# Attention pairs from heads in different 64-partition halves, with scores in two shared or alternating PSUM banks

### What does this kernel compute?

```python
def masked_softmax(s, mask):
    s = jnp.where(mask, s, NEG_INF)
    m = jnp.max(s, axis=-1, keepdims=True)
    p = jnp.where(mask, jnp.exp(s - m), 0.0)
    return p / jnp.maximum(jnp.sum(p, axis=-1, keepdims=True), TINY)

s_w = jnp.einsum('bqgjd,bkgd->bgjqk', qrc, kw).astype(jnp.float32) * scale
p_w = masked_softmax(s_w, m_w)
o_w = jnp.einsum('bgjqk,bkgd->bqgjd', p_w.astype(vw.dtype), vw)
```

### Which lines change?

The pairs of NSA and of the first layer are now heads h and h+1, one from each half. The scores of a pair's two heads go to two banks: 4 and 5 for all pairs at first, in the left or the right half of the bank by turns; from pair 13 of the first layer and pair 17 of NSA on, the odd pairs take banks 2 and 3. Instead of a fixed distance, TensorE waits for the masking of the last earlier pair that has a bank in common: that is the pair just before while banks 4 and 5 are shared, and two pairs before once they alternate. At the first pair that uses banks 2 and 3 it also waits until their former contents have been read. The second block keeps its placement, and the memory attention its default one.

```diff
--- before.py
+++ after.py
@@ -632,9 +632,9 @@
 
 
 
-    def __init__(self, k, name, pairs, place=None, ahead=2):
+    def __init__(self, k, name, pairs, place=None):
         s = k.sems
-        self.k, self.pairs, self.ahead = k, pairs, ahead
+        self.k, self.pairs = k, pairs
         self.place = place or (lambda i, u: (4 + i % 2, u * S))
         self.scores, self.masked, self.exps = s(name + "_scores"), s(name + "_masked"), s(name + "_exps")
         self.turned, self.copied, self.out = s(name + "_turned"), s(name + "_copied"), s(name + "_out")
@@ -646,6 +646,9 @@
     def group(self, i):
         return sum(p["last"] for p in self.pairs[:i])
 
+    def banks(self, i):
+        return {self.place(i, u)[0] for u in range(2)}
+
     def score(self, i, u):
 
         bank, col = self.place(i, u)
@@ -658,8 +661,9 @@
                 p = self.pairs[i]
                 if ready is not None:
                     ready(pe, i)
-                if i >= self.ahead:
-                    pe.wait_ge(self.masked, 2 * (i - self.ahead + 1))
+                same = [j for j in range(i) if self.banks(j) & self.banks(i)]
+                if same:
+                    pe.wait_ge(self.masked, 2 * (same[-1] + 1))
                 for u, head in enumerate(p["heads"]):
                     ins = pe.matmul(self.score(i, u), head["q"], head["k"], start=True, stop=head.get("bias") is None)
                 for u, head in enumerate(p["heads"]):
@@ -1091,15 +1095,14 @@
 
         def unit_pair(group, t, h, q_tile, key, value, mask):
 
-            p0 = (h % 2) * 64
             return {
-                "keys": P * (t + 1), "scale": 0.125, "mask": mask, "cols": [64 * h, 64 * h + 128],
-                "last": h == 5, "units": [8 * group + h, 8 * group + h + 2],
+                "keys": P * (t + 1), "scale": 0.125, "mask": mask, "cols": [64 * h, 64 * h + 64],
+                "last": h == 6, "units": [8 * group + h, 8 * group + h + 1],
                 "heads": [{
-                    "q": feat[p0:p0 + 64, q_tile + i // 2, t * P:(t + 1) * P],
-                    "k": feat[p0:p0 + 64, key(i), 0:P * (t + 1)],
+                    "q": feat[64 * (i % 2):64 * (i % 2) + 64, q_tile + i // 2, t * P:(t + 1) * P],
+                    "k": feat[64 * (i % 2):64 * (i % 2) + 64, key(i), 0:P * (t + 1)],
                     "v": value(i),
-                } for i in (h, h + 2)],
+                } for i in (h, h + 1)],
             }
 
         def b_value(h):
@@ -1109,10 +1112,10 @@
             return lambda c: proj[:, c, A_V:A_V + 64]
 
         pairs = [unit_pair(t, t, h, 8, lambda h: 12 + h // 2, b_value, causal[:, t, 0:P * (t + 1)])
-                 for t in range(T) for h in (0, 1, 4, 5)]
+                 for t in range(T) for h in (0, 2, 4, 6)]
         pairs += [unit_pair(T + t, t, h, 0, lambda h: 4, a_value, key_mask[:, t, 0:P * (t + 1)])
-                  for t in range(T) for h in (0, 1, 4, 5)]
-        att = Attention(k, "att", pairs)
+                  for t in range(T) for h in (0, 2, 4, 6)]
+        att = Attention(k, "att", pairs, lambda i, u: ((2 if i > 12 and i % 2 else 4) + u, i % 2 * S))
 
         slot = lambda grp: out[:, grp % 2, (512 if grp < 2 else 0):(1024 if grp < 2 else 512)]\
             .rearrange("p (h d) -> p h d", d=64)
@@ -1313,7 +1316,12 @@
                         ins.then_inc(ix_scores, 1)
                     mem.pe(pe, range(8 + 2 * n, min(10 + 2 * n, 32)))
 
-                att.pe(pe, between=index_scores)
+                def banks_free(pe, i):
+                    if i == 13:
+                        pe.wait_ge(mem.copied, 4)
+                        pe.wait_ge(ix_relu, 8)
+
+                att.pe(pe, banks_free, index_scores)
                 pe.wait_ge(att.stored, 4)
                 turn_out.pe(pe)
                 residual.pe(pe, lambda pe, f: turn_out.wait_done(pe, f))
@@ -1581,19 +1589,18 @@
             for half in range(2):
                 for branch, (key_tile, v_col) in enumerate(((8, C_VS), (12, C_VW))):
                     group = 4 * t + 2 * half + branch
-                    for h in (0, 1, 4, 5):
-                        p0 = (h % 2) * HD
+                    for h in (0, 2, 4, 6):
                         pairs.append({
                             "keys": P * (t + 1), "scale": 0.125, "mask": causal[:, t, 0:P * (t + 1)],
-                            "cols": [HD * h, HD * h + 2 * HD], "last": h == 5,
-                            "units": [8 * group + h, 8 * group + h + 2],
+                            "cols": [HD * h, HD * h + HD], "last": h == 6,
+                            "units": [8 * group + h, 8 * group + h + 1],
                             "heads": [{
-                                "q": feat[p0:p0 + HD, i // 2, t * P:(t + 1) * P],
-                                "k": feat[p0:p0 + HD, key_tile + i // 4, 0:P * (t + 1)],
+                                "q": feat[HD * (i % 2):HD * (i % 2) + HD, i // 2, t * P:(t + 1) * P],
+                                "k": feat[HD * (i % 2):HD * (i % 2) + HD, key_tile + i // 4, 0:P * (t + 1)],
                                 "v": lambda c, v=v_col + HD * (i // 4): proj[:, c, v:v + HD],
-                            } for i in (8 * half + h, 8 * half + h + 2)],
+                            } for i in (8 * half + h, 8 * half + h + 1)],
                         })
-        att = Attention(k, "att", pairs)
+        att = Attention(k, "att", pairs, lambda i, u: ((2 if i > 16 and i % 2 else 4) + u, i % 2 * S))
         gates, gated = s("gates"), s("gated")
         ct_doubled, doubled = s("ct_doubled"), s("doubled")
 
@@ -1917,7 +1924,11 @@
                     if i < 16:
                         mem.pe(pe, [16 + i])
 
-                att.pe(pe, between=between)
+                def bank_free(pe, i):
+                    if i == 17:
+                        pe.wait_ge(mem.copied, 4)
+
+                att.pe(pe, bank_free, between)
                 pe.wait_ge(gated, att.groups)
                 turn_out.pe(pe)
                 residual.pe(pe, lambda pe, f: turn_out.wait_done(pe, f))
@@ -1991,7 +2002,7 @@
                         } | ({"bias": bias[:, i, 2 * HD * (1 - t):2 * HD * (1 - t) + S]} if branch == 0 else {})
                           | ({"start": neg_sink[:, i:i + 1]} if branch == 2 else {}) for i in (2 * h, 2 * h + 1)],
                     })
-        att = Attention(k, "att", pairs, lambda i, u: (4 + u, i % 2 * S), 1)
+        att = Attention(k, "att", pairs, lambda i, u: (4 + u, i % 2 * S))
         sink_in, sink_out, sink_added = s("sink_in"), s("sink_out"), s("sink_added")
 
         store = plain_finish(att, 4, HD, lambda grp: proj[:, grp % 2, (NA_Q, DL_Q, SW_Q)[grp // 2]:][:, 0:S]
```

### Where does the old version spend its time?

The page is one execution under the profiler, slowest core; times in us unless marked ns, Lnnn a source line. Parts: engine busy times, 40 slices in busy tenths (PEclk is TensorE's granted clock), DMA queues, the critical chain, the costliest instruction groups (busy, mean ns, idle before and its releaser), DMA issues. The chain is left out here.

```text
span 1812.9 us, 27212 instructions
## 1 busy us (share of the span) xinstructions
PE 1700.7 (94%) x11063; PEld 1527.8 (84%) x11063; DVE 1145.4 (63%) x1675; ACT 828.8 (46%) x1250; POOL 456.0 (25%) x518
## 2 busy tenths in 40 slices
PE   7899799999988996999999999999999999899998
PEld 6767689987876775999888898799988889879997
DVE  5757656554634666555446886677845697668773
ACT  5434444434432444444344335466544433646652
POOL 1600100001430001000024880324403596213430
PEclk9989899999977998999999999999999999999999
DMA  7502247655520023565655443476565544257651
GB/s 255 182 24 92 71 129 200 187 186 183 183 84 24 24 70 97 141 197 180 201 155 198 136 134 125 117 200 181 181 201 171 167 135 140 98 161 209 186 186 70
DMA packets 293164, 265.58 MB, mean 146 GB/s; under 512 B 18608, under 2 KB 254128, under 8 KB 293040
## 3 DMA queue, kind: packets, MB, share of 16 engines
q1 hardware_dynamic: 293040, 263.85, 46.8%
HBM read 262.78 MB, written 1.05 MB: 146 GB/s over the span
## 5 line engine op out<-in xcount | busy, mean ns | idle before, releaser
L144 DVE TENSOR_TENSOR w_lo<-w_raw,w_hi 128x2048 fp32r<-128x2048 f32 (+1 forms) x246 | 566.1, 2303 | 299.4 <-ACT w_hi L143 293.5
L143 ACT ACTIVATE w_hi<-w_raw 128x2048 fp32r<-128x2048 f32 (+1 forms) x246 | 464.8, 1893 | 226.9 <-PE bank L466 126.6
L1511 PE MATMUL bank<-h_hi,w_hi 128*128 128x256 f32 x1984 | 566.2, 285 | 1.9 <-PEq L2033 0.6
L1512 PE MATMUL bank<-h_lo,w_hi 128*128 128x256 f32 x1984 | 561.7, 283 | 0.0
L1513 PE MATMUL bank<-h_hi,w_lo 128*128 128x256 f32 x1984 | 561.5, 283 | 0.0
L1511 PEld LDWEIGHTS bank<-h_hi,w_hi 128*128 128x128 f32 x1984 | 381.1, 192 | 3.6 <-issue 2.9
L1512 PEld LDWEIGHTS bank<-h_lo,w_hi 128*128 128x128 f32 x1984 | 381.1, 192 | 0.3
L1513 PEld LDWEIGHTS bank<-h_hi,w_lo 128*128 128x128 f32 x1984 | 381.0, 192 | 0.0
L396 PE MATMUL bank<-w_hi,h_hi 128*128 128x512 f32 (+3 forms) x368 | 137.0, 372 | 10.9 <-DVE w_lo L144 6.0
L397 PE MATMUL bank<-w_lo,h_hi 128*128 128x512 f32 (+3 forms) x368 | 135.8, 369 | 0.0
L398 PE MATMUL bank<-w_hi,h_lo 128*128 128x512 f32 (+3 forms) x368 | 135.7, 369 | 0.0
(11 more groups left out here) (431 smaller groups left out, 2975.8 us busy)
## 6 DMA issues: line engine op xcount, KB each, us to landing
w_raw<-in_w_in SPq DMA_DIRECT2D x48, 1024.0 KB, 5.1
w_raw<-in_ffn_w_in SPq DMA_DIRECT2D x88, 512.0 KB, 5.1
w_raw<-in_w_up SPq DMA_DIRECT2D x88, 512.0 KB, 5.2
w_raw<-in_ffn_w_out SPq DMA_DIRECT2D x22, 1024.0 KB, 4.9
w_raw<-in_w_down SPq DMA_DIRECT2D x22, 1024.0 KB, 4.9
w_raw<-in_nsa_w_in SPq DMA_DIRECT2D x10, 1024.0 KB, 5.2
w_raw<-in_ab_w_in SPq DMA_DIRECT2D x8, 1024.0 KB, 7.9
w_raw<-in_mem_w_kv SPq DMA_DIRECT2D x8, 1024.0 KB, 5.1
```

The costliest lines, as they stand in the source:

```text
L143: return act.activation(hi, raw, ACT.Copy)
L144: return dve.tensor_tensor(self.lo[:, cut_slot, 0:k * n], raw, hi.bitcast(F32), ALU.subtract)
L1511: pe.matmul(out, h, hi[:, f, :], start=(f == 0), stop=False)
L1512: pe.matmul(out, h, lo[:, f, :], start=False, stop=False)
```

### How long did it take before?

| what | value |
|---|---|
| time, median of 3 runs (lowest to highest) | 1818.41 us (1818.01 to 1819.34) |
| the profiled execution: its own time | 1814.88 us |
| the profiled execution: span | 1812.9 us |
| PE busy (TensorE matmul) | 1700.7 us (94%) |
| PEld busy (TensorE weight load) | 1527.8 us (84%) |
| DVE busy (VectorE) | 1145.4 us (63%) |
| ACT busy (ScalarE) | 828.8 us (46%) |
| POOL busy (GpSimd) | 456.0 us (25%) |
| DMA | 265.58 MB, 146 GB/s over the span |
| first block's pairs of layer 0 (DSA and MoBA) | scored between 90.9 and 159.1 us, 16 pairs |
| first block's pairs of layer 1 (NSA) | scored between 574.9 and 646.0 us, 32 pairs |

### Faster or slower?

The kernel now needs 0.5% less time.

The changed kernel takes 1808.81 us, median of 5 runs (1808.15 to 1810.33), against 1818.41 us before: a ratio of 0.995, with a 95% interval of 0.9935 to 0.9965, or 9.1 us less (6.4 to 11.8); the two medians are 9.6 us apart. The profiled execution took 1808.15 us.

What follows compares the result with a forecast made beforehand. The prediction took TensorE to bound the kernel where the change acts. Its terms, 6.9 + 3.2 - 1.5 + 2.5 = 11.1 us gained, led to 1807.5 us, between 1802 and 1814 us.

Steps and rivals of the forecast that it cites:

- TensorE bounds the attention: Attention: TensorE is busy for 37.14 of 38 us in NSA's second half and 64.79 of 71 us in the first layer.
- A pair with 256 keys gains 0.43 us, as the second block's rows show: Scoring of 256 keys: four matmuls overlap as in the second block, showing 0.70 us in place of 1.13.
- A pair with 128 keys gains about 0.2 us: Scoring of 128 keys, where 0.71 us is shown: estimated to gain about half of 0.43 us, 0.2 us.
- NSA gains 6.9 + 3.2 us, less 1.5 us for VectorE's finish of each group: NSA: 16 pairs of each kind gain 0.43 and 0.2 us; VectorE's finish of each four pairs takes off 1.5 us.
- The first layer gains half of its 5.0 us: First layer, 8 pairs of each kind: 5.0 us at most, counted as 2.5 us because TensorE idles behind VectorE's picking of keys.
- The wait for the masking of the pair just before costs little: Between two scorings: TensorE's turns, outputs and a memory piece take longer than the masking, so the stricter wait costs little.
- The rival: Early pairs, 30 or so: shared banks make each wait some 0.5 us, 15 us in all, about 1822 us; slower: chance 0.04.
- All of the gain reaches the end: Behind the attention: all 11.1 us lie on the path, since TensorE goes on to the output projection directly.

### Why was the prediction right, and where it was off?

The main cause of the measured outcome is that the two heads of an attention pair now lie in different 64-partition halves, so that their scoring matmuls overlap: with 256 keys the scoring holds TensorE for 0.63 us in place of 1.06, with 128 keys for 0.42 in place of 0.64, at the full clock. The change made the kernel 0.5% faster (ratio 0.995, 0.9935 to 0.9965), 9.1 us against the 11.1 us forecast. With the new banks and the new wait but the old pairs, the ratio was 1.0004 (0.999 to 1.0018) and the scoring held TensorE for 1.06 us, so that the halves are the cause, and the banks by themselves are not. That the sum came so near is in part luck: NSA was counted at 8.6 us where its trace shows 6.9, the first layer at 2.5 us where it gave 7.1 (4.7 to 9.6) when it was changed alone, and the two errors offset each other.

The Trainium skill, "TensorEngine Tiling (Array Packing)", section "Tiling Modes", has it that "different tiles can execute LdWeights and Matmul in parallel". This case's trace agrees: the four weight loads of a 256-key pair took 0.73 us together before and 0.30 us after, and two of its four matmul records now begin in the first 0.2 us, where one did before. The same page, section "Restrictions and Gotchas", says that different row tiles cannot access the same PSUM bank at the same time. No run here puts the two halves' scores in one bank, so that this was not tried, and whether the two banks are needed for the gain is not shown.

The steps of the prediction, one by one:

- *TensorE bounds the attention.* Right for NSA before: 37.1 of 38 us busy in its second half. After the change it idles there for 3.1 of 35 us. For the first layer it holds less, as told below.
- *A pair with 256 keys gains 0.43 us, as the second block's rows show.* Right: the scoring shows 0.70 us, the row of the second block, and the pitch fell from 2.48 to 2.06 us.
- *A pair with 128 keys gains about 0.2 us.* Right: the step fell from 0.64 to 0.42 us, and the pitch of NSA's pairs from 2.15 to 1.94.
- *NSA gains 6.9 + 3.2 us, less 1.5 us for VectorE's finish of each group.* The mechanism is right, the term taken off too small. NSA's scorings span 64.2 us in place of 71.1, 6.9 us less in place of 8.6. A finish now lengthens one interval from 2.06 to about 2.78 us, three times among the 16 pairs with 256 keys, or 2.2 us; the step from the second pair with 256 keys to the third, 2.04 us already before, is still 2.01 us; and one step between pairs with 128 keys took 3.15 us, behind a 1.91 us rounding of weights on ScalarE that held up the exponentials (2.80 us before, behind the same work). With NSA alone changed the kernel took 5.3 us less (2.7 to 7.8), which holds the 6.9 us.
- *The first layer gains half of its 5.0 us.* This is the mis-sized term: changed alone, the layer gave 7.1 us (4.7 to 9.6), and in the traces its scorings span 61.6 us in place of 68.2. The half was taken off for TensorE's waits behind VectorE, and at the full clock these waits did take the gain back. From the first scoring to the end of the first wait for VectorE (90.94 to 111.41 us before, 90.75 to 110.38 after, both at a clock of 1.00) six scorings became 1.74 us shorter (4 x 0.22 + 2 x 0.43), but the stretch only 0.84 us: TensorE waited 1.78 us there for VectorE's copy of the turned exponentials in place of 0.92. What the prediction left out is the granted clock. Most of the 6.6 us arose in the next stretch, up to the ninth scoring, where TensorE stands in part at the low level (windows before and after; the clock is the third number from the end):

```profile
111.41:135.33 23.92, 21.20 (x66) 14.75 (x66) 12.78 (x41) 5.07 (x15) 0.00 (x0) 0.64 0.13 45
```

```profile
110.38:129.04 18.66, 17.49 (x66) 11.59 (x66) 11.55 (x35) 5.06 (x15) 0.00 (x0) 0.73 0.18 57
```

That stretch took 5.3 us less, with 3.7 us less of TensorE's work and 1.6 us less of waiting. Its two scorings account for 1.2 us (1.06 and 2.00 us before, 1.16 and 0.68 us after, the longer one of each at the low level); the rest of the work is the same matmuls at a higher clock. The same stretch took 23.9 us in all three profiled executions with the old pairs in this layer and 18.6 to 20.5 us in the five with the new ones, so that this gain goes with the pairs (the whole of the layer's scorings spanned 68.2 to 77.8 us and 61.5 to 66.0 us). Of the two stretches behind it, one became 1.25 us longer and one 1.34 us shorter. Why the clock comes back earlier with the new pairs stays open. The waits were not all VectorE's picking of keys, either: before, the longest one ended behind a 2.29 us split of weights on VectorE:

```profile
116.13 2.29 DVE L144 TENSOR_TENSOR w_lo<-w_raw,w_hi 128x2048 fp32r<-128x2048 f32 x1
...
119.08 1.97 PE L692 MATMUL bank<-ab_proj,ab_turned_exps 128*128 128x64 f32 x8 [2.73 <-DVE ab_turned_exps L737]
```

- *The wait for the masking of the pair just before costs little.* Right. With that wait for all pairs (two shared banks throughout) NSA took 64.2 us as well, and the kernel ran at 0.9928 (0.991 to 0.9946) in one run and 0.9953 (0.9937 to 0.9969) in another, beside 0.9943 (0.9927 to 0.996) for the changed kernel in the latter. The rival, 15 us for these waits, did not show: the alternation of banks is worth nothing that can be measured.
- *All of the gain reaches the end.* The traces of attention show 13.5 us, the two spans 6.6 us. The missing 6.9 us are not shown to be a cost of the change: behind NSA's last scoring the same work took 1166.9 us in the trace of before and 1174.9 us in the first one of the changed kernel, but 1167.3 us in a second trace of that same kernel, and 1164.7 to 1171.6 us in five others. One stretch of the same 1903 matmuls there, with 298.6 us at a clock of 1.00 before, took 301.5 us at 0.98 in that first trace. By the ratios, 9.1 and 10.3 us arrive (0.995 of 1818.41 and 0.9943 of 1815.56 us).

### What carries over to other kernels?

Where a matmul contracts over 64 partitions and TensorE is the busy engine, run it beside one from the other half (here each wrote to its own PSUM bank, and a shared one was not tried); the price can be read beforehand from any place in the same kernel that already does so. When the pitch shrinks, look for the longest job of the next engine that was hidden under the old pitch: here VectorE's 1.76 us finish, once in four pairs, took back a third of the gain on the 256-key pairs. And before an extra pair of banks is brought in to avoid a wait, see in the timeline whether that wait would end before the engine's other work does.

### What did the runs show of the hardware?

A stretch that only partly fills TensorE can vary far more, as a share of its time, than the whole kernel does: the first layer's attention, unchanged, took 68.2 us at a mean granted clock of 0.85 in one execution and 77.7 us at 0.71 in another, while 23 runs of the kernel before lay between 1812.2 and 1824.5 us. Of these 9.5 us, 6.0 arose before the fifth pair was scored: from 92 to 104 us the clock was 1.00 in the one and 0.50 in the other, though TensorE had been idle for 0.88 us just before the first scoring in both. The low level is half of the full one, 1.2 GHz in place of 2.4: in the kernel before, the clock stood at 0.50 from 123 to 135 us, and there the four matmul records of an index scoring with 256 keys showed 2.07 us in place of 1.13. Ahead of that stretch TensorE had idled for 2.73 us, up to 119.08, for the copy of the turned exponentials; in the kernel after, an idle time of 1.78 us, up to 110.38, stood ahead of its first low stretch, while one of 1.75 us, up to 131.87, was followed by a clock of 1.00 from 132 to 140 us. A difference of one trace against one other of under 10 us says little about this kernel unless the clock of each stretch is compared first.
